# A two-layer hybrid decoder step on eight cores: beginning without the two barrier stages, with most modulation pieces moved into the attention passes

### What does this kernel compute?

```python
def adaln(c, w, b):
    mod = (jax.nn.silu(c) @ w + b)[:, None, :]
    return jnp.split(mod, 3, axis=-1)

def even_layer(x, c, g, aw, ab, w_in, cw, cb, w_out, conv_prev, buf_k, buf_v):
    shift, scale, gate = adaln(c, aw, ab)
    h = rmsnorm(x, g) * (1 + scale) + shift
    z = h @ w_in
    bg, cg, xv, ga, q, k, v, gb = split_cols(z, [W_A, W_A, W_A, W_A, W_B, W_B, W_B, W_B])
...
    y_a, conv_new = short_conv(bg, cg, xv, cw, cb, conv_prev)
    y_a = y_a * jax.nn.silu(ga)
...
        o = dilated_attn_prompt(q, k, v, slopes)
...
    y_b = o.reshape(Bn, L, W_B).astype(x.dtype) * jax.nn.silu(gb)
    out = jnp.concatenate([y_a, y_b], axis=-1) @ w_out
    return x + gate * out, conv_new, k_new, v_new

def odd_layer(x, c, g, aw, ab, w_in, pw, ps, w_out, pool_prev, ret_prev, pos0):
    shift, scale, gate = adaln(c, aw, ab)
    h = rmsnorm(x, g) * (1 + scale) + shift
    z = h @ w_in
    u, gc, q, k, v, gd = split_cols(z, [W_C, W_C, H_D * DK_D, H_D * DK_D, W_D, W_D])
...
    y_c, pool_new = pool_mix(u, pool_prev, pos0, pw, ps)
    y_c = y_c * jax.nn.silu(gc)
...
        ret_new, o = retention_prompt(qf, kf, vf, log_g)
...
    o = o * lax.rsqrt(jnp.mean(o * o, axis=-1, keepdims=True) + EPS)
    y_d = o.reshape(Bn, L, W_D).astype(x.dtype) * jax.nn.silu(gd)
    out = jnp.concatenate([y_c, y_d], axis=-1) @ w_out
    return x + gate * out, pool_new, ret_new.astype(x.dtype)
```

### What was edited?

The two first stages and their barriers go; every engine starts in the third stage. Only shift and scale of layer 0 (four pieces of 512 columns, one product each with prompt and samples together as five columns) are projected ahead of the rows. Rows come as groups of four tiles for the first half, each followed by head 0's keys, values, queries and both gates for its 512 tokens; the squares are summed on ScalarE, the row scale is taken on VectorE, the root on GpSimd. The sixteen tiles of the second half are placed in head 0's pass (FIRST). The other modulation pieces, 32 of 128 columns, two a head, are placed in the passes (PIECES) and written to DRAM, from which layer 1's columns come back ahead of the first output projection. Constants that are used late are loaded late. In layer 1 the pooled rows are written in the order in which the product reads them (four VectorE instructions for one, a contiguous moving operand), the eviction of retention's keys and values moves from VectorE to ScalarE, and the turn of the gated rows moves ahead of the next keys' turn. Semaphores and buffers are shared anew. The diff, cut:

```diff
...
@@ -151,8 +147,7 @@
     Ysc = nc.dram_tensor("Ysc", [SEQ // 256, 128, 16, 256], BF16).ap()
     xrow = I["xp"].rearrange("(s i r) d -> s r i d", s=2, r=16)
     X1 = nc.dram_tensor("X1", [OWN, D], F32).ap()
-    MODS = nc.dram_tensor("MODS", [2, 3, NS, D], F32).ap()
-    GATE = nc.dram_tensor("GATE", [2, D], F32).ap()
+    MODS = nc.dram_tensor("MODS", [2, 3, NS + 1, D], F32).ap()
     X1S = nc.dram_tensor("X1S", [NS, D], F32).ap()
...
-            e.dma_start(out=dst[r0:r0 + nr, :], in_=src.rearrange("(j p) -> j p", p=128)).then_inc(*cin.up(None, 16))
-        for L in range(2):
-            aw, ab, gn = ((I["ada_w_e"], I["ada_b_e"], I["norm_e"]), (I["ada_w_o"], I["ada_b_o"], I["norm_o"]))[L]
-            if L:
-                e.wait_ge(*ada_dve.at(("mod", 0)))
-            e.dma_start(out=m.ab4, in_=ab.partition_broadcast(4)).then_inc(*tbl_in.up(None, 16))
-            e.dma_start(out=m.abg, in_=ab[2 * D:3 * D].partition_broadcast(128)).then_inc(*tbl_in.up(None, 16))
-            e.dma_start(out=m.g4, in_=gn.partition_broadcast(4)).then_inc(*tbl_in.up(L, 16))
-            awv = aw.rearrange("(k p) n -> p k n", p=128)
-            for j in range(6):
-                pi = 6 * L + j
-                if pi >= 2:
-                    e.wait_ge(*ada_pe.at(("piece", pi - 2)))
-                e.dma_start(out=m.awp[pi % 2], in_=awv[:, :, j * 512:(j + 1) * 512]).then_inc(*awp_in[pi % 2].up(pi, 16))
...
-        for L in range(2):
-            pA = take(e, ("psA", L), ada_dve.at(("gsc", L)))
-            for j in range(6):
-                pi = 6 * L + j
-                w = m.awp[pi % 2]
-                pS = take(e, ("pS", pi), ada_dve.at(("s", pi)))
-                e.wait_ge(*awp_in[pi % 2].at(pi))
-                for k in range(8):
-                    i = e.matmul(pS[0:NS, :], lhsT=m.scT[:, k, 1:1 + NS], rhs=w[:, k, :], start=k == 0, stop=k == 7)
-                i.then_inc(*ada_pe.up(("s", pi)))
-                if j < 4:
-                    for c4 in range(4):
-                        cc = j * 4 + c4
-                        for k in range(8):
-                            i = e.matmul(pA[:, cc:cc + 1], lhsT=w[:, k, c4 * 128:(c4 + 1) * 128], rhs=m.scT[:, k, 0:1],
-                                         start=k == 0, stop=k == 7)
-                else:
-                    pG = take(e, ("pG", pi), ada_dve.at(("gate", pi)))
-                    for k in range(8):
-                        i = e.matmul(pG[:, :], lhsT=m.screp[:, k, :], rhs=w[:, k, :], start=k == 0, stop=k == 7)
-                i.then_inc(*ada_pe.up(("piece", pi)))
-        stage_end(e)
...
-        for ti in range(NTI):
-            e.wait_ge(*n0.x_in[ti % 3].at(ti))
-            norm_pre_dve(e, n0, ti, n0.xbuf[ti % 3])
-            if ti % 2 == 1:
-                norm_post_dve(e, n0, ti)
-        e.wait_ge(*n0.xs_in.at())
-        norm_sample_dve(e, n0, xs4)
-        stage_end(e, n0.dve.at())
-
...
+    m_off = A.off
+    W3.append(A.alloc("w3", [8, 384], BF16))
+    kT1_ = A.alloc("kT", [OWN], BF16)
+    V31_ = A.alloc("V3", [16, 128], BF16)
...
+    FIRST = ["N16 cg3", "N17 xv3", "N18 cg0", "N19 xv0", "N20 bg0", "N21 K0", "N22 cg1", "N23 K1", "N24 xv1", "N25 K2", "N26 T0 bg1", "N27 K3",
+             "N28 cg2", "N29 T1 K4", "N30 xv2", "N31 K5", "bg2 K6", "T2 bg3 K7", "q0 q1", "T3 q2 q3"]
+    PIECES = [(h, s) for h in range(NH) for s in (5, 20 if h % 2 else 14)]
+
...
+        def turned(g):
+            tr = [take(e, ("f", g, b), (f.hd if b % 2 else f.ha).at(("g", g))) for b in range(4)]
+            e.wait_ge(*f.xd.at(4 * g + 3))
+            for b in range(4):
+                pb = tr[b].bitcast(BF16)
+                for j in range(2):
+                    for t4 in range(4):
+                        i = e.transpose(pb[:, j * 512 + t4 * 128:j * 512 + (t4 + 1) * 128],
+                                        f.xn[(4 * g + t4) % 8][:, (2 * b + j) * 128:(2 * b + j + 1) * 128], ident_b)
+                i.then_inc(*f.tr.up((g, b)))
+
+        def tile(ti):
+            p = take(e, ("f", "n", ti), (f.hd if ti % 2 else f.ha).at(ti))
+            pb = p.bitcast(BF16)
+            e.wait_ge(*f.xd.at(ti))
+            for j in range(8):
+                i = e.transpose(pb[:, j * 128:(j + 1) * 128], f.xn[ti % 2][:, j * 128:(j + 1) * 128], ident_b)
+            i.then_inc(*f.tr.up(ti))
+
+        def piece(n):
+            p = take(e, ("l", "piece", n), l.am.at(n))
+            e.wait_ge(*l.aw_in.at(n))
+            for k in range(8):
+                i = e.matmul(p[0:5, 0:128], lhsT=scT[:, k, :], rhs=l.awq[:, k, :], start=k == 0, stop=k == 7)
+            i.then_inc(*l.ap.up(n))
+
         def unit(h, u):
...
@@ -798,18 +670,47 @@
                 i = e.transpose(p[:].bitcast(BF16)[:, 0:NS], src, ident_b[0:NS, 0:NS])
                 i.then_inc(*l.t_pe.up((seg, g)))
 
-        for c in range(8):
-            rows(0, c)
-            if c % 2:
-                turn(0, c // 2)
-        for c in range(4):
-            proj(-1, "q", c)
-        proj(0, "ga", 0)
-        proj(0, "ga", 1)
+        e.wait_ge(*cin.at())
+        p = take(e, "setup", setup.at())
+        e.transpose(p[:, 0:80], PB1[0:80, :], cst["ident_f"][0:80, 0:80])
+        e.transpose(p[:, 128:192], PB2[0:64, :], cst["ident_f"][0:64, 0:64]).then_inc(*setup_pe.up())
+        e.wait_ge(*ada_sc.at())
+        for j in range(4):
+            p = take(e, ("f", "p", j), f.m.at(("p", j)))
+            e.wait_ge(*f.w_in[j % 2].at(j))
+            for k in range(8):
+                i = e.matmul(p[0:5, :], lhsT=scT[:, k, :], rhs=f.awp[j % 2][:, k, :], start=k == 0, stop=k == 7)
+            i.then_inc(*f.ap.up(j))
+        p = take(e, ("f", "col"), f.col.at())
+        e.wait_ge(*f.m.at())
+        for j in range(16):
+            i = e.transpose(p[:, j * 5:(j + 1) * 5], f.m5[:, j * 128:(j + 1) * 128], cst["ident_f"][0:5, 0:5])
+        i.then_inc(*f.mt.up())
+        turned(0)
+        for g in range(4):
+            e.wait_ge(*f.ha.at(("g", g)))
+            e.wait_ge(*f.hd.at(("g", g)))
+            rows(0, 2 * g)
+            rows(0, 2 * g + 1)
+            proj(-1, "q", g)
+            if g < 3:
+                turned(g + 1)
+            turn(0, g)
+            proj(0, "ga", g)
+            proj(0, "gb", g)
+            if g == 2:
+                p = take(e, ("f", "s"), f.ha.at("s"))
+                e.wait_ge(*f.sd.at("h"))
+                pb = p.bitcast(BF16)
+                for j in range(8):
+                    i = e.transpose(pb[:, j * NS:(j + 1) * NS], f.hb[:, j * 128:(j + 1) * 128], ident_b[0:NS, 0:NS])
+                i.then_inc(*f.spe.up())
+        ring[0] = [6, 7]
         for h in range(NH):
-            proj(h, "ga", 2)
-            proj(h, "ga", 3)
-            for c in range(4):
+            if h:
+                proj(h, "ga", 2)
+                proj(h, "ga", 3)
+            for c in range(4 if h else 0):
                 proj(h, "gb", c)
             if h % 2:
                 z(h // 2, "g")
@@ -827,7 +728,11 @@
                     weigh(h, x)
                 if h % 2 and s in TAIL:
                     tail(h // 2, TAIL[s])
+                if (h, s) in PIECES:
...
+                e.wait_ge(*f.tr.at(ti))
+                for j in range(8):
+                    i = e.activation(out=hT[:, j, ti * 128:(ti + 1) * 128], in_=pb[:, j * 128:(j + 1) * 128], func=AF.Identity,
+                                     bias=shT[:, 0, j:j + 1], scale=gsc[:, 0, j:j + 1])
+                i.then_inc(*f.ha.up(ti))
+            if ti + 2 < NTI:
+                square(ti + 2)
+
         def unit(h, u):
             c = int(u[-1])
             nh = h + 1
-            if u[0] == "K":
+            if u[0] == "N":
+                tile(int(u[1:]))
+            elif u[0] == "K":
                 p = bk(("l", "K", nh, c)).rearrange("p (j n) -> p j n", j=2)
...
+            group(g)
+            for c in range(2):
+                if g < 3 or c == 0:
+                    square(4 * g + 4 + 2 * c)
+                    square(4 * g + 5 + 2 * c)
+                unit(-1, "K%d" % (2 * g + c))
+            unit(-1, "q%d" % g)
+            gate(0, "ga", g)
+            gate(0, "gb", g)
+            if g == 2:
+                e.wait_ge(*f.spe.at())
+                pb = bk(("f", "s")).bitcast(BF16)
+                e.activation(out=hT[:, :, SEQ:SEQ + NS], in_=view(pb[:, 0:8 * NS], [8, NS]), func=AF.Copy).then_inc(*f.ha.up("s"))
         for h in range(NH):
             for kind in ("ga", "gb"):
-                for c in range(4):
+                for c in range(4 if h else 0):
...
 
     def l_dve(e):
-        e.tensor_scalar(out=l.flag64, in0=ones_b, scalar1=cst["late"][:, 0:1], scalar2=None, op0=ALU.mult).then_inc(*l.one.up("flag"))
+        def xn(ti):
+            e.wait_ge(*f.x_in[ti % 4].at(ti))
+            e.wait_ge(*f.rs.at(ti))
+            if ti >= 18:
+                e.wait_ge(*f.tr.at(ti - 2))
+            elif ti >= 8:
+                e.wait_ge(*f.tr.at(((ti - 8) // 4, 3)))
```

(180 more changed lines are left out.)

455 lines of the change are left out of this document (209 added, 246 removed).

### What did one profiled run look like?

The page is one execution under the profiler, slowest core; times in us unless marked ns, Lnnn a source line. Parts: engine busy times, 40 slices in busy tenths (PEclk is TensorE's granted clock), DMA queues, the critical chain, the costliest instruction groups (busy, mean ns, idle before and its releaser), DMA issues.

```text
span 3172.6 us, 58133 instructions; the slowest of 8 cores (3143.9 to 3172.6 us)
## 1 busy us (share of the span) xinstructions
PE 2631.2 (83%) x20191; PEld 1390.0 (44%) x20474; DVE 1287.5 (41%) x2372; ACT 1177.4 (37%) x2193; POOL 752.7 (24%) x805
## 2 busy tenths in 40 slices
PE   7892116989899989999898985788799899999888
PEld 4351114555555545555554542333354234555443
DVE  0003552464555445464544544122224433434333
ACT  0003443545455545545454552334312122333312
POOL 0000001333333333333332233222201311111223
PEclk8876558999999999999999997999899789999989
DMA  3332225334434343334344253735330312202434
GB/s 118 114 106 68 80 67 80 65 46 85 33 81 61 71 61 63 70 47 84 33 81 58 61 92 62 179 106 175 102 33 2 45 12 41 41 24 51 97 96 134
DMA packets 329583, 231.99 MB, mean 73 GB/s; under 512 B 187594, under 2 KB 293746, under 8 KB 327244
## 3 DMA queue, kind: packets, MB, share of 16 engines
q1 hardware_dynamic: 215016, 185.59, 20.7%
q0 software_dynamic: 114288, 42.67, 14.4%
HBM read 206.64 MB, written 64.48 MB: 85 GB/s over the span
## 4 chain that ended last, share of the span: by engine, by line
PE 65%; DVE 11%; issue 8%; ACT 8%; DMA 3%; POOL 2%; SPq 1%; DVEq 0%; another core or an unknown queue 0%; ACTq 0%; POOLq 0%
PE pair L673 16%; PE pair L1413 7%; PE pair L684 4%; PE pair L2379 4%; PE pair L1628 4%; PE pair L1757 3%; PE pair L281 3%; PE pair L2021 3%; DVE pair L970 3%; PE pair L287 3%; PE pair L725 2%; PE pair L751 2%; PE pair L1734 2%; PE pair L2014 1%; ACT hT L403 1%
## 5 line engine op out<-in xcount | busy, mean ns | idle before, releaser
L970 DVE SCALAR_TENSOR_TENSOR pair<-T,pair 128x512 f32<-128x512 bf16 x704 | 453.0, 691 | 417.5 <-PE pair L725 401.2
L879 ACT ACTIVATE pT<-pair 128x1024 bf16<-128x1024 f32 x352 | 360.5, 1024 | 513.4 <-DVE pair L970 486.7
L673 PE MATMUL pair<-hT,w 128*128 128x512 bf16 x1888 | 455.9, 384 | 67.9 <-issue 20.6
L673 PEld LDWEIGHTS pair<-hT,w 128*128 128x128 bf16 x2048 | 184.3, 98 | 258.3 <-issue 67.6
L1413 PE MATMUL pair<-hT,yt 128*128 128x512 bf16 x1000 | 234.5, 394 | 49.2 <-ACT hT_first L1446 14.7
L684 PE MATMUL pair<-w,hT 128*128 128x256 bf16 x2048 | 250.4, 277 | 18.7 <-DMA w<-w_in_e 10.1
L673 PE MATMUL pair<-hT,wg 128*128 128x512 bf16 x1000 | 223.4, 379 | 2.9 <-issue 2.4
L684 PEld LDWEIGHTS pair<-w,hT 128*128 128x128 bf16 x2048 | 193.8, 99 | 54.8 <-issue 24.3
L387 PE MATMUL pair<-ident_b,xn 128*128 128x128 bf16 x256 | 32.4, 307 | 196.5 <-ACT xn L380 196.5
L751 PE MATMUL pair<-pT,V 128*64 128x64 bf16 (+3 forms) x3328 | 145.0, 216 | 43.0 <-ACT pT L879 28.6
L1413 PEld LDWEIGHTS pair<-hT,yt 128*128 128x128 bf16 x1024 | 101.3, 100 | 177.7 <-issue 67.6
(11 more groups left out here) (286 smaller groups left out, 4132.3 us busy)
## 6 DMA issues: line engine op xcount, KB each, us to landing
xbuf<-xp SPq DMA_DIRECT2D x64, 512.0 KB, 4.3
V<-VN SPq DMA_DIRECT2D x32, 512.0 KB, 5.6
yt<-Ysc SPq DMA_DIRECT2D x16, 1024.0 KB, 5.1
awp<-ada_w_e SPq DMA_DIRECT2D x6, 2048.0 KB, 8.6
awp<-ada_w_o SPq DMA_DIRECT2D x6, 2048.0 KB, 8.0
w<-w_in_e POOLq DMA_DIRECT2D x48, 256.0 KB, 7.2
VN<-V SPq DMA_DIRECT2D x16, 512.0 KB, 2.7
k_p<-kvo SPq DMA_DIRECT2D x64, 128.0 KB, 1.9
```

What stands on the lines that cost most here:

```text
L673: i = e.matmul(p[:, :], lhsT=W[:, k, c0:c0 + 128], rhs=hT[:, k, t0:t0 + 512], start=k == 0, stop=k == 7)
L879: e.activation(out=l.pT[J % 3].rearrange("p h n -> p (h n)"), in_=pair[J % 2][:, :], func=AF.Exp).then_inc(*l.exp.up(J))
L970: i = e.scalar_tensor_tensor(out=v, in0=t, scalar=float(SLOPES[2 * g + hh] * DIL[kind[1]]), in1=v, op0=ALU.mult, op1=ALU.add)
```

### How fast was the old version?

| what | value |
|---|---|
| three timed runs | 3176.20, 3304.98 and 3506.97 us, median 3304.98 us |
| the profiled execution, its own time | 3174.16 us |
| its span (slowest core, 6) | 3172.6 us, cores 3143.9 to 3172.6 us |
| granted TensorE clock, mean of the cores | 0.911 to 0.916 of full speed |
| TensorE / VectorE / ScalarE / GpSimd busy | 2631.2 / 1287.5 / 1177.4 / 752.7 us (83 / 41 / 37 / 24%) |
| chain that ended last | PE 65%, DVE 11%, issue 8%, ACT 8%, DMA 3% |
| modulation stage, then norm stage | to about 254 us, then to about 489 us |
| first attention job | about 557 us |

### What was expected?

The prediction took TensorE, 90% busy in the passes, to bound the kernel once attention runs. Its terms summed as 3174 - 415 + 95 - 65 = 2789 us, stated as 2800 us, range 2735 to 2910 us.

### Faster or slower?

Faster: a run takes 10.0% less time than it did.

The changed kernel is faster: ratio 0.9005 to the kernel before, 95% interval 0.894 to 0.9069. The profiled execution took 2863.61 us where the one before took 3174.16 us, 311 us less; the prediction gave 374 us less. On the stated median of before, 3304.98 us, which holds executions at a lower granted clock, the ratio stands for 2976 us, above the range. The four timed executions of the changed kernel had a median of 2886.21 us, the fastest of them being the profiled one.

A forecast was written before the change was run, and what follows sets the result against it.

The forecast's parts named there:

- The beginning: Stretch before attention, with four modulation pieces and four 512-token groups: attention starts near 140 us instead of 557, 415 us less.
- The row tiles in head 0's pass: Sixteen row tiles and their squares moved into head 0's pass, on half-busy ScalarE and VectorE: 35 us more.
- The later modulation pieces: 32 later pieces, eight f32 products of 128 columns each, on TensorE, the bounding engine: 55 us more.
- The loads ahead of the output projection: Column loads ahead of the first output projection: 5 us more.
- Pooling: Second layer's pooling product, operand written in order instead of read strided: about 2.8 us saved in each of 16 units, 45 us less.
- Retention: Second layer, TensorE's wait for gated rows in 50 chunks: keys on ScalarE and the new order save 20 us.
- The rival: Short pieces and row tiles on two free PSUM banks stall every head 25 us; kernel ends at 3250 us; slower given 0.02.

### Why the prediction held in direction and fell short in size

The main cause of the measured outcome is the beginning. The first attention bias comes 392 us earlier (548.6 to 156.1 us, median of the eight cores): the second layer's modulation, the gate third of the first layer's, and half of the row tiles no longer stand ahead of it, and the two barriers are gone. The later stretches together give back 84 us of it, so 309 us are left. The traces of the slowest cores show the parts (387 us there). Norming, projecting and turning all rows up to the first bias took from 254 to 542 us, with the granted clock at 0.51 and TensorE busy for 32 of 235 us in the norm stage; now half of the rows are normed and projected between 76 and 154 us, which is 210 us less. The second layer's modulation (130 to 254 us) and the gate third of the first (101 to 130 us) make up 153 us, and the four pieces that stay 24 us. That the beginning is the cause is read from the two traces; no run put a barrier, a piece or the row tiles back by themselves, so the parts are not separated by experiment.

Step by step:

- **The beginning, forecast at 415 us less, measured at 392 us.** The mechanism was right. Attention was forecast to begin near 140 us and began at 156.1 us, and it was said to have begun at 557 us before, where the median is 548.6 us (541.7 us on the slowest core). Two things made it later than 140 us. The first modulation product starts at 44.3 us (median) instead of the 23 us assumed, and the pieces end at 80.0 us, where the first group of rows was forecast near 70 us. GpSimd's weight loads, which now run at once with SyncE's, slowed the issue of the small parameter rows from 0.3 us to between 0.43 and 2.8 us each. With those loads held back the first product came at 19.9 us and the last piece ended at 73.7 us, against 42.6 and 79.7 us in another run of the same chip, and the first attention bias came 6 us earlier: the order of the issues shifts the wait more than it removes it. And a group of 512 tokens took 20 us instead of 17 us: its 32 row products took 5.3 us in three of the four groups, at a granted clock of 0.83 to 0.89, where 3.5 us were priced.
- **The row tiles in head 0's pass, forecast at 35 us, measured at 59 us.** Adding up the work of ScalarE and VectorE left out TensorE. On the slowest core it was idle for 39 us instead of 4 us and busy for 96 us instead of 68 us, though not every part of that is separated by a run. The tiles go one at a time through two shared banks, each held through eight evictions (477 ns each on ScalarE, 335 ns on VectorE), and TensorE waited 20 us for the ones on ScalarE. The turns of the tiles and two modulation pieces hold TensorE for some 15 us. The products that were there before are slower by about 11 us (128 of 256 columns took 19.5 instead of 15.3 us, and 128 of 512 columns 437 instead of 379 ns each), with the granted clock at 0.85 instead of 1.00. The store and reload of V and twelve other loads stand ahead of the next tile in SyncE's queue; with the queue reordered head 0 took 6 us less, and the waits for ScalarE stayed at 21 us.
- **The later modulation pieces, forecast at 55 us, measured at 26 us in heads 1 to 15.** The time per piece was nearly right (28 of them held TensorE 56 us, 2.0 us each, where 1.75 us were forecast), but not all of it lay on the path. With seven eighths of these products left out the fifteen heads took 1335.5 instead of 1358.6 us: 23 us for the 52 us that seven eighths of their thirty pieces hold the engine. The rest went into time in which TensorE had stood idle: 5.7% of the passes before and 3.5% after, which is 28 us less over the fifteen heads. The 90% busy time on which the forecast took TensorE to have no room was itself read on a core with matmul records missing; a core with complete records shows 94%.
- **The loads ahead of the output projection, forecast at 5 us, measured at 8 us** (9.8 more ahead of it, 1.4 less in it).
- **Pooling, forecast at 45 us less, measured at 16 us more. This is the term that failed, 61 us of the 76 us by which the terms were off in sum.** The forecast priced the strided operand on TensorE and put the side that writes at nothing, and it took TensorE's saving for the stage's. TensorE's part came as said: with the rows written and read in order, the reordering left out, the product fell from 1092 to 401 ns and from 61.3 to 18.0 us in all. But the reordering did not vanish, it moved to VectorE, where an instruction that spreads 128 two-byte elements over every eighth place takes 0.93 us, against 0.29 us for the same elements in order and 0.69 us for all 512 in order (busy time in the stage: 78.6, 28.2 and 21.6 us). With the pooled rows written as before, the stage took 214.2 us instead of 231.3 us; with four instructions in order 192.0 us; with one in order 185.5 us. So the scatter costs 39 us, the three further instructions 6.5 us, and the product's contiguous read is worth 29 us, not 45: TensorE's idle time in the stage rose from 18 to 35 us, most of it waiting for VectorE.
- **Retention, forecast at 20 us less, measured at 25 us less.** The wait for the gated rows in a hundred microseconds fell from 5.1 to 0.4 us and TensorE's busy time rose from 90.7 to 97.8 us (with a dozen matmul records missing in the former). The moved evictions and the new order were not separated, so that the size came near does not show which of them brought it.

The misses of 22, 24, -29, 3, 61 and -5 us add up to 76 us, the difference between the 385 us of the prediction's own terms and the 309 us measured; its total of 2800 us had already taken 11 us off that. That the misses of the beginning and of the row tiles (46 us) were partly made good by the pieces and retention (34 us) is luck: the errors have nothing to do with each other. On the profiled 3174 us the 2800 us are a ratio of 0.882, below the measured interval of 0.894 to 0.9069, and the measured 2864 us lie inside the range of 2735 to 2910 us; on the stated median of 3304.98 us the ratio of 0.9005 stands for 2976 us, above it.

The rival, that short pieces and row tiles on two shared banks stall every head by 25 us and the kernel ends at 3250 us, did not come about: heads 1 to 15 became longer by 26 us together, 1.7 us a head. What it describes shows in head 0 alone, where the row tiles are.

On the scatter, the Trainium skill, Vector Engine (DVE) Microarchitecture Reference, section Measured stream behaviour on trn2, gives 1.0417 ns for a column of a built-in operation and says that a destination alone which steps 24 words of four bytes every element takes about 2.5 ns. The traces agree with the first: from 290 ns for 128 elements to 691 ns for 512 is 1.04 ns each. For two-byte elements sixteen bytes apart, a form near the second and not the same, they show more: 0.61 us of busy time for 128 elements is 4.8 ns each, or some 4.1 ns without the part that the instruction in order has too (0.61 less 0.22 us over 128 elements, and 1.04 ns added); the measurement decides. Why one such write costs that much is left open here.

On the two queues at the beginning, the Trainium skill, DMA: Bandwidth & Descriptors, section Queues, rings and completion order, says that each DMA engine takes turns between the queue rows that have work, a packet at a time. The runs show the two queues in each other's way, though not the turns themselves: SyncE's issues of small rows took 0.43 to 2.8 us while GpSimd's loads ran and 0.36 to 0.50 us with those held back. They are not the only cause of a slow issue: with GpSimd's loads still held back, that of a row tile of 512 KB behind two modulation pieces took 3.1 us.

### What carries over to other kernels?

A stride that is taken off one engine is put on another: price the writer with the new pattern per element, not per instruction, before the reader's gain is counted, and ask which of the two bounds the stage. Work that is moved into a stage whose bounding engine is some 94% busy can cost less than its own time (here about half), while small work that holds a shared buffer through a chain of evictions can cost its latency on top, as the row tiles in head 0 suggest. A start in which the engines wait for each other in turn, with TensorE busy for 32 of 235 us, is worth overlapping with the work behind it (here 392 us earlier). Before an idle share is used as room or as none, take it from a core whose matmul records are complete.

### What did the runs show of the hardware?

- A VectorE instruction with bf16 output of 128 elements per partition took 286 to 294 ns in the mean in order and 933 ns with the elements eight places apart (0.22 and 0.61 us by busy time), with single ones up to 1600 ns. Its inputs were read in order both times.
- A TensorE product of 512 columns took 1092 ns in the mean with a bf16 moving operand read sixteen elements apart (1075 to 1097 ns in all 64, at a granted clock of 0.86 in the stage), and 401 ns read in order (376 to 634 ns, at 0.91).
- The issue of a small parameter row on SyncE took 0.28 to 0.50 us with GpSimd's queue quiet, and 0.43 to 2.8 us while its weight loads were under way.
- The 32 products of 256 columns that project the rows of a group took 3.65 us in the kernel before, and 5.3 us in three of the four groups of the changed one, where the granted clock was 0.83 to 0.89.
